# Eight-core hybrid block: four weight slabs issued ahead of eight others, two gate slabs used earlier, one split moved

## The chip, the cores and the metric

The kernel runs on all 8 cores of one Trainium2 chip (cores 0 to 3 are one die, 4 to 7 the other). Every core computes 64 of the 512 tokens; there is no exchange between cores. The metric is the device time of the slowest core in microseconds (us).

## The reference

```python
xn = rmsnorm(h, norm_mix_g[l])
proj = xn @ w_in[l] + b_in[l]
lru_x, lru_g, q, k, v, g_lru, g_attn = jnp.split(proj, IN_OFFSETS, axis=-1)
y_lru = rglru_branch(lru_x, lru_g, ...)      # conv, gates, scan over the tokens
y_attn = sliding_window_attention(q, k, v, attn_sinks[l])
merged = (jax.nn.sigmoid(g_lru) * (y_lru @ w_o_lru[l])
          + jax.nn.sigmoid(g_attn) * (y_attn @ w_o_attn[l]))
h = h + merged @ w_out[l]
hn = rmsnorm(h, norm_ffn_g[l])
h = h + peer_ffn(hn, ...)    # top 16 of 128*128 experts per head, 8 heads; rows of peer_u and peer_v gathered
```

The model width is 1024, everything is float32, and each token picks 8 x 16 experts, whose rows (4 KB each in two tables) are gathered from memory.

## The kernel before

**Weights as slabs.** All dense weights are stored in memory as slabs of 128 x 1024 float32 (512 KB). `SLAB_ORDER` lists 84 of them: `lru` 0 to 7 (the input projection of the recurrence, one slab for one tile of 128 channels), `kv`, `q`, `lru_g`, `g_lru`, `g_attn`, `o_attn`, `o_lru`, `out` and the query projections `pq0` to `pq3` of the expert stage. SyncE (SP) issues one transfer for each slab, in that order, on one queue.

**Where they land.** 75 slabs go into `ring`, a buffer of 17 places; the slab with ring index n needs the place of index n - 17. A place comes free when TensorE has used the slab (semaphore `slab_used`, counted through all slabs but `lru`), or, for an `lru` slab, when VectorE has split it (`w_lo_ready`). By this count `o_attn` 4 takes the place of `lru` 7, `o_attn` 5 and 6 those of `g_lru` 4 and 5, `out` 0 and 1 those of `g_lru` 6 and 7, and `out` 2 and 3 those of `g_attn` 0 and 1. The other nine slabs (`EARLY`: `o_attn` 7 and `o_lru` 0 to 7) land in memory that the recurrence stage uses before: `o_attn` 7 waits for tile 6 of the recurrence projection (`lru_done` 7), the eight `o_lru` slabs for tile 7 (`lru_done` 8). Because SP works in order, a slab that has to wait holds back all behind it.

**The recurrence stage.** For each of 8 tiles, ScalarE rounds the slab (`upper`, line 461), VectorE subtracts (`lower`, line 687: the "split"), TensorE multiplies the rounded part (line 1182) and the rest (line 1158), then VectorE normalises (`raw`), ScalarE does the first convolution tap (line 497), VectorE the other three (`taps`, line 752), TensorE the gates (`lru_gates`, line 1193), and then come `gate_product`, `decay`, `square`, `root` and `scan`. The order of all this on each engine is written out by hand, with attention and the other projections (`folded`, line 1204) put in between. `softmax_shift` (lines 829 to 837) and `softmax_norm` (844 to 848) stand between the steps of VectorE; TensorE waits for the latter (`probs_ready`) before it transposes the probabilities (line 1291). `y_half` (line 856) hands the recurrence's result to TensorE in two halves, for the `o_lru` slabs.

**The stage behind it.** TensorE multiplies by `o_lru` and `out` (line 1322), then by `pq0` (line 1383). From the scores of this first query VectorE picks experts (`expert`, line 1013), and GpSimd (POOL) issues 128 gathers (8 batches, two tables, 8 each; line 437) of 128 rows of 4 KB, on a second queue; a gather waits for the landing of the eighth before it. VectorE forms dot products (line 1101), TensorE the weighted sums (line 1426).

Of the kernel before, what the change touches and what calls it, by code (L numbers as in the profile page):

```python
# [28 lines left out]
KB = D // P  # L29
# [29 lines left out]
SLAB_ORDER = (  # L59
    [("lru", 0), ("lru", 1)] + [("kv", i) for i in range(4)]  # L60
    + [("q", 0), ("q", 1), ("lru", 2), ("q", 2), ("q", 3), ("lru", 3)] + [("q", i) for i in range(4, 8)]
    + [("lru", 4)] + [("lru_g", i) for i in range(4)] + [("lru", 5)] + [("lru_g", i) for i in range(4, 8)]
    + [("lru", 6)] + [("g_lru", i) for i in range(4)] + [("lru", 7)] + [("g_lru", i) for i in range(4, 8)]
    + [(n, i) for n in ("g_attn", "o_attn", "o_lru", "out") for i in range(8)]
    + [(f"pq{r}", i) for r in range(4) for i in range(4)])
SLAB = {key: i for i, key in enumerate(SLAB_ORDER)}

EARLY = [("o_attn", 7)] + [("o_lru", i) for i in range(8)]
RING_SLABS = [key for key in SLAB_ORDER if key not in EARLY]

FOLDED_ORDER = [key for key in SLAB_ORDER if key[0] != "lru"]
DONE = {name: i + 1 for i, (name, _) in enumerate(FOLDED_ORDER)}
# [40 lines left out]
class Steps:  # L113
# [5 lines left out]
    def do(self, instruction):  # L119
        instruction.then_inc(self.sem, 1)  # L120
        self.n += 1
        return self.n
# [4 lines left out]
    def chain(self, instruction):  # L127
        self.wait(self.do(instruction))


def released(i):

    name, n = RING_SLABS[i]
    return ("split", n + 1) if name == "lru" else ("used", FOLDED_ORDER.index((name, n)) + 1)


def build(nc, x_t, x_own, real, slabs, gates_w, sub_keys, vecs, rows, mats, lates, late_halves,
          u_emb, v_emb, out):
    with ExitStack() as ctx:
# [119 lines left out]
        def cols(name, n):  # L259
            return vec[:, VEC[name]:VEC[name] + n]  # L260
# [67 lines left out]
        def upper_ready(m):  # L328

            return (second_hi_ready, 1) if m == 1 else (w_hi_ready, max(m, 1))  # L330
# [9 lines left out]
        def rows_of(i):  # L340
# [9 lines left out]

            return place(RING_SLABS[slot - RING])

        def place(key):

            return early[EARLY.index(key)] if key in EARLY else ring[:, RING_SLABS.index(key) % RING, :]

        def loaded(key):

            if key in EARLY:
                return early_ready[EARLY.index(key)], 16  # L360
            turn, n = divmod(RING_SLABS.index(key), RING)
            return slab_ready[n], 16 * (turn + 1)
# [10 lines left out]
        @block.sync  # L373
        def _(sp):
            sp.dma_start(row_pair, rows.rearrange("(h t) n -> h t n", h=2)[:, 0, :]).then_inc(row_loaded, 16)
            sp.dma_start(pair_eye, late_halves[:, EYE:EYE + P]).then_inc(row_loaded, 16)
            sp.dma_start(real_pair, real[0:2, :]).then_inc(row_loaded, 16)
            sp.dma_start(vec[:], vecs).then_inc(vec_loaded, 16)
            for i, key in enumerate(SLAB_ORDER):
                if i == SLAB["pq0", 0]:  # L380

                    sp.wait_ge(gated, KB)
                    sp.wait_ge(square_ready, KB)
                    sp.dma_start(h1[:], x_own).then_inc(h1_loaded, 16)
                    sp.dma_start(keys[:], sub_keys).then_inc(keys_loaded, 16)
                if key in EARLY:

                    sp.wait_ge(lru_done, KB - 1 if EARLY.index(key) == 0 else KB)
                    if EARLY.index(key) == 0:
                        sp.dma_start(bias_rows, late_halves).then_inc(halves_loaded, 16)  # L390
                    elif EARLY.index(key) == 1:
                        sp.dma_start(gain_rows, lates.rearrange("(h t) n -> h t n", h=2)[:, 0, :])\
                            .then_inc(halves_loaded, 16)
                elif RING_SLABS.index(key) >= RING:

                    what, n = released(RING_SLABS.index(key) - RING)
                    sp.wait_ge(w_lo_ready if what == "split" else slab_used, n)
                sp.dma_start(place(key), slabs[i]).then_inc(loaded(key)[0], 16)
                if i == 0:
                    for k in range(KB):  # L400
                        sp.dma_start(ib[:, k, :], x_t[:, k, :]).then_inc(x_loaded[k], 16)
                if i == 1:
                    sp.dma_start(mat[:], mats).then_inc(mat_loaded, 16)
                if i == SLAB["lru", 2]:
                    sp.dma_start(gw[:], gates_w).then_inc(gw_loaded, 16)
            sp.wait_ge(out_ready, 1)
            sp.dma_start(out, hn[:]).then_inc(out_stored, 16)
            sp.wait_ge(out_stored, 16)
# [232 lines left out]
        def _(dve):  # L641
# [42 lines left out]
            def lower(m):  # L684

                dve.wait_ge(*upper_ready(m))
                v.tensor_tensor(w_lo[:, m % 2, :], place(("lru", m)),
                                w_hi[:, m % 2, :].bitcast(F32), ALU.subtract).then_inc(w_lo_ready, 1)

            def gate_product(m):  # L690

                dve.wait_ge(gate_sig, m + 1)
                v.scalar_tensor_tensor(out=ib[:, m, :], in0=ib[:, m, :], scalar=1.0, in1=xc[:, m % PLACES, :],
                                       op0=ALU.add, op1=ALU.mult).then_inc(gated, 1)
# [53 lines left out]
            def taps(m):  # L748

                dve.wait_ge(tap_ready, m + 1)  # L750
                for k in range(3):
                    ins = v.scalar_tensor_tensor(out=xc[:, m % PLACES, :], in0=lru_in[:, k:k + T],  # L752
                                                 scalar=col("conv_w", 8 * k + m), in1=xc[:, m % PLACES, :],
                                                 op0=ALU.mult, op1=ALU.add)
                    if k < 2:
                        chain(ins)
                ins.then_inc(conv_ready, 1)
# [67 lines left out]
            def softmax_shift():  # L825
                top, shift = stats[:, 2, :], stats[:, 3, :]
                dve.wait_ge(scores_ready, 1)
                for b in range(2):
                    do(v.tensor_tensor(sc[:, 4 * b:4 * b + 4, :].rearrange("p j (c k) -> p j c k", c=2),
                                       bank[4 + b][:].rearrange("p (j c k) -> p j c k", j=4, c=2),  # L830
                                       cols("key_bias", 2).unsqueeze(1).unsqueeze(3)
                                       .to_broadcast([P, 4, 2, OWN]), ALU.add))
                step.wait()
                chain(v.tensor_reduce(top, sc[:], X, ALU.max))
                chain(v.tensor_tensor(top, top, cols("sinks", SCORES), ALU.max))
                do(v.tensor_tensor(shift, cols("sinks", SCORES), top, ALU.subtract))
                do(v.tensor_tensor(sc[:], sc[:], top.unsqueeze(2).to_broadcast([P, SCORES, NEAR]), ALU.subtract))
                step.wait()
                dve.sem_inc(shifted, 1)
# [61 lines left out]
            lower(6)  # L901
            taps(5)
            softmax_shift()
            gate_product(4)
            scan(0)
            softmax_norm()

            raw(6)
            lower(7)
            taps(6)  # L910
            gate_product(5)
            scan(1)
# [232 lines left out]
        def _(pe):  # L1145
            mm = nc.tensor.matmul

            def slab(key):
                pe.wait_ge(*loaded(key))
                return place(key)  # L1150
# [45 lines left out]
            def folded(name, x, ks=range(KB)):  # L1196

                if ks[0] == 0 and READ[name] > 2:

                    pe.wait_ge(sum_read, READ[name] - 2)  # L1200
                for k in ks:
                    w = slab((name, k))
                    for h in range(2):
                        last = mm(bank[BANK[name]][OWN * h:OWN * (h + 1), :], x(k), w[:, HALF * h:HALF * (h + 1)],  # L1204
                                  start=(k == 0), stop=(k == KB - 1))
                    last.then_inc(slab_used, 1)
# [78 lines left out]
            lru_tile(6)  # L1285
            lru_gates(5)
            folded("g_lru", own, second_half)
            pe.wait_ge(probs_ready, 1)
            for b in range(2):
                for j in range(4):  # L1290
# [14 lines left out]
                last = nc.tensor.transpose(bank[5][:, P * j:P * (j + 1)], lru_g[:, P * j:P * (j + 1)], ident)  # L1305
            last.then_inc(gelu_turned, 1)
            lru_gates(6)
            folded("g_attn", own, range(5))
            lru_gates(7)
            folded("g_attn", own, range(5, KB))  # L1310
            pe.wait_ge(ya_ready, 1)
            folded("o_attn", lambda k: ya_t[:, k, :])

# [260 lines left out]
```

## Time and profile before

| | |
|---|---|
| median of 3 runs | 386.31 us (386.21 to 387.92) |
| profiled execution: its own time | 384.13 us |
| its span (core 5, the slowest) | 382.3 us |
| spans of the cores | 374.7 to 382.3 us |
| bytes read from memory, slowest core | 115.33 MB, 302 GB/s over the span |
| TensorE, VectorE, ScalarE, GpSimd busy | 67%, 59%, 29%, 37% |

The span runs from the first to the last instruction of the slowest core; its own time is 1.8 us longer, which lies around the span. In the page's second part the span is cut in 40 equal slices of 9.56 us. A digit there is a busy share in tenths, and the DMA share is the mean over the core's 16 DMA engines.

### The profile page before, as it was taken

The page shows a single profiled execution, that of the slowest core. Times are in us where ns is not written, and L with a number is a line of the kernel's source. Part 1 is how long each engine was busy: PE and PEld are TensorE (multiplying, and loading weights), DVE is VectorE, ACT ScalarE, POOL GpSimd, SP SyncE. Part 2 cuts the span into 40 slices and gives each one's busy share as a digit, 9 for nine tenths or more (in the row PEclk, how much of TensorE's full clock was granted, in tenths as well). Part 3 has the DMA queues.
Part 4 walks back from the last instruction along what each step waited for, and adds up shares of the span by engine and source line. Part 5 has one row for each costly group of instructions (what it writes and reads, how often), then busy time and mean ns, then how long its engine had stood idle before and what let it go on. Part 6 is the DMA issues. An engine that isn't in the chain of part 4 may idle for free.

```text
span 382.3 us, 3682 instructions; the slowest of 8 cores (374.7 to 382.3 us)
## 1 busy us (share of the span) xinstructions
PE 257.2 (67%) x1250; PEld 119.0 (31%) x1250; DVE 223.9 (59%) x516; ACT 109.8 (29%) x176; POOL 140.3 (37%) x132
## 2 busy tenths in 40 slices
PE   8899999999999989855740830912725507309095
PEld 3584555555734556633200100200101102002031
DVE  1697588959999326545947037855078572460730
ACT  4742588696698103403110001100001100000000
POOL 0000000000000000756667457666476566675840
PEclk9999999999999888855675665765765955958779
DMA  6999999996799999999999999999999999999993
GB/s 111 341 325 336 327 324 330 332 320 192 184 313 334 328 334 333 294 335 306 337 311 304 309 270 287 299 328 317 319 308 303 330 324 331 327 305 328 304 331 145
DMA packets 32584, 115.85 MB, mean 303 GB/s; under 512 B 3626, under 2 KB 3884, under 8 KB 32434
## 3 DMA queue, kind: packets, MB, share of 16 engines
q0 software_dynamic: 18432, 67.12, 55.0%
q1 hardware_dynamic: 14132, 48.49, 40.0%
q8 instruction: 10, 0.16, 0.2%
q14 instruction: 10, 0.08, 0.1%
HBM read 115.33 MB, written 0.26 MB: 302 GB/s over the span
## 4 chain that ended last, share of the span: by engine, by line
DMA 44%; PE 33%; issue 10%; POOL 9%; DVE 2%; ACT 1%; POOLq 0%; DVEq 0%
DMA ring<-v_emb,expert 10%; PE bank L1204 9%; DMA rows_in<-u_emb,expert 9%; DMA rows_early<-u_emb,expert 7%; PE bank L1182 7%; DMA rows_early<-v_emb,expert 6%; DMA ring<-u_emb,expert 6%; DMA ring<-slabs 5%; POOL rows_in L437 4%; PE bank L1158 3%; POOL ring L437 3%; PE bank L1227 2%; PE bank L1193 2%; PE bank L1217 2%; PE bank L1167 2%
## 5 line engine op out<-in xcount | busy, mean ns | idle before, releaser
L437 POOL DMA_INDIRECT rows_in<-u_emb,expert x21 | 19.9, 947 | 159.9 <-DVE expert L1013 151.8
L1426 PE MATMUL bank<-ring,w_sel 128*64 128x512 f32 x100 | 34.3, 815 | 42.5 <-DVE w_sel L1115 38.3
L1101 DVE CUSTOM_DVE_ANT_0 ring<-ring,x_wide 128x1024 f32<-128x1024 f32 x26 | 31.9, 1225 | 46.4 <-DMA ring<-u_emb,expert 45.8
L617 ACT ACTIVATE acts<-dots 128x8 f32<-128x8 f32 x8 | 1.7, 208 | 154.9 <-DVEq L1104 154.9
L1426 PE MATMUL bank<-rows_early,w_sel 128*64 128x512 f32 x64 | 22.1, 815 | 33.7 <-DVE w_sel L1115 30.3
L1426 PE MATMUL bank<-rows_in,w_sel 128*64 128x512 f32 x76 | 23.1, 735 | 24.1 <-DVE w_sel L1115 21.5
L1101 DVE CUSTOM_DVE_ANT_0 rows_in<-rows_in,x_wide 128x1024 f32<-128x1024 f32 x21 | 25.7, 1226 | 21.2 <-DMA rows_in<-u_emb,expert 20.8
L437 POOL DMA_INDIRECT ring<-u_emb,expert x26 | 24.3, 936 | 24.0 <-DMA ring<-v_emb,expert 8.7
L437 POOL DMA_INDIRECT ring<-v_emb,expert x25 | 29.6, 1183 | 9.6 <-issue 7.2
L1204 PE MATMUL bank<-ring,xg_near 128*64 128x512 f32 x128 | 29.2, 599 | 0.0
L1426 PEld LDWEIGHTS bank<-ring,w_sel 128*64 128x64 f32 x100 | 7.3, 176 | 70.4 <-DVE w_sel L1115 42.4
L437 POOL DMA_INDIRECT rows_in<-v_emb,expert x19 | 24.3, 1278 | 11.5 <-issue 4.2
L1383 PE MATMUL bank<-ring,after_lower 128*64 128x128 f32 x256 | 21.3, 331 | 7.9 <-DMA ring<-slabs 7.9
L437 POOL DMA_INDIRECT rows_early<-v_emb,expert x16 | 20.8, 1302 | 11.2 <-DMA rows_in<-u_emb,expert 9.3
L1182 PE MATMUL bank<-x_hi,w_hi 128*128 128x512 f32 x56 | 22.5, 401 | 0.0
L1182 PE MATMUL bank<-x_lo,w_hi 128*128 128x512 f32 x56 | 21.9, 391 | 0.0
L1383 PEld LDWEIGHTS bank<-ring,after_lower 128*64 128x64 f32 x256 | 18.1, 168 | 11.4 <-DMA ring<-slabs 7.0
L1426 PEld LDWEIGHTS bank<-rows_early,w_sel 128*64 128x64 f32 x64 | 4.9, 174 | 50.1 <-DVE w_sel L1115 32.2
L752 DVE SCALAR_TENSOR_TENSOR xc<-lru_in,vec,xc 128x512 f32<-128x512 f32 x24 | 18.0, 750 | 2.4 <-ACT xc L497 1.8
L1426 PEld LDWEIGHTS bank<-rows_in,w_sel 128*64 128x64 f32 x76 | 5.3, 159 | 40.4 <-DVE w_sel L1115 23.0
L1101 DVE CUSTOM_DVE_ANT_0 rows_early<-rows_early,x_wide 128x1024 f32<-128x1024 f32 x9 | 11.0, 1226 | 7.5 <-DMA rows_early<-u_emb,expert 7.3
L1204 PEld LDWEIGHTS bank<-ring,xg_near 128*64 128x64 f32 x128 | 8.5, 136 | 20.1 <-issue 20.1
(269 smaller groups left out, 473.7 us busy)
## 6 DMA issues: line engine op xcount, KB each, us to landing
ring<-slabs SPq DMA_DIRECT2D x75, 512.0 KB, 17.0
rows_early<-slabs SPq DMA_DIRECT2D x8, 512.0 KB, 11.4
ib<-x_t SPq DMA_DIRECT2D x8, 256.0 KB, 8.0
keys<-sub_keys SPq DMA_DIRECT2D x1, 1024.0 KB, 18.6
gw<-gates_w SPq DMA_DIRECT2D x1, 512.0 KB, 16.1
rows_wide<-slabs SPq DMA_DIRECT2D x1, 512.0 KB, 8.8
ring<-u_emb,expert POOLq DMA_INDIRECT x26, 12.2
ring<-v_emb,expert POOLq DMA_INDIRECT x25, 12.5
```

The lines of the kernel that those rows point to most:

```text
L437: pool.indirect_dma_start(rows_of(i), None, (u_emb, v_emb)[table], bass.IndirectOffsetOnAxis(expert[:, r, GROUPS * h2 + g:GROUPS * h2 + g ...
L752: ins = v.scalar_tensor_tensor(out=xc[:, m % PLACES, :], in0=lru_in[:, k:k + T], scalar=col("conv_w", 8 * k + m), in1=xc[:, m % PLACES, :] ...
L1101: v.tensor_tensor_reduce(slot, slot, x_wide[:], 1.0, 0.0, ALU.mult, ALU.add, dots[:, batch % 2, g:g + 1]).then_inc(dot_done, 1)
L1158: last = mm(bank[m % 2][:], w_lo[:, m % 2, cols_of(k)], x_hi[:, k, :], start=False, stop=(k == KB - 1))
L1167: mm(bank[0][:], w_hi[:, 0, cols_of(k)], x_part[:, k, :], start=(k == 0 and x_part is x_hi), stop=False)
L1182: mm(bank[m % 2][:], w_hi[:, m % 2, cols_of(k)], x_part[:, k, :], start=(k == 0 and x_part is x_hi), stop=False)
L1193: last = mm(bank[2 + g][to, :], gw[at, g, m, :], xc[at, m % PLACES, :], start=True, stop=True)
L1204: last = mm(bank[BANK[name]][OWN * h:OWN * (h + 1), :], x(k), w[:, HALF * h:HALF * (h + 1)], start=(k == 0), stop=(k == KB - 1))
L1217: last = mm(bank[BANK["kv"]][:], xg_near[:, k, :], w, start=(k == 0), stop=(k == KB - 1))
L1227: mm(bank[ROW_BANK + c][:, 0:n], pair_eye, row_pair[:, HALF * c:HALF * c + n], start=True, stop=True)\
L1383: last = mm(bank[QUERY_BANK[r % 2][p]][OWN * h:OWN * (h + 1), 0:P], hg_t[:, TURNED[4 * half_k + n], :], w[:, P * (2 * n + h):P * (2 * n + ...
L1426: last = mm(bank[OUT_BANK][OWN * h:OWN * (h + 1), :], w_sel[:, batch % 2, g, :], rows_of(i)[:, HALF * h:HALF * (h + 1)], start=(batch == 0 ...
```

## The change

Three edits. In SP's order, `out` 0 to 3 move from behind the eight `o_lru` slabs to a place ahead of them (their places in memory stay). On TensorE, `g_attn` 0 and 1 are multiplied ahead of the transposes of the probabilities and of recurrence tile 7, instead of behind the gates of tile 6; the later `g_attn` pieces are cut 2 to 5 and 6 to 7, instead of 0 to 4 and 5 to 7. On VectorE, `lower(7)` moves from behind `raw(6)` to behind `softmax_shift`.

```diff
+AHEAD = [("out", i) for i in range(4)]
+ISSUE_ORDER = [key for key in SLAB_ORDER if key not in AHEAD]
+ISSUE_ORDER[ISSUE_ORDER.index(("o_lru", 0)):ISSUE_ORDER.index(("o_lru", 0))] = AHEAD
...
-            for i, key in enumerate(SLAB_ORDER):
+            for key in ISSUE_ORDER:
+                i = SLAB[key]
...
             softmax_shift()
+            lower(7)
             gate_product(4)
             scan(0)
             softmax_norm()
 
             raw(6)
-            lower(7)
             taps(6)
...
             folded("g_lru", own, second_half)
+            folded("g_attn", own, range(2))
             pe.wait_ge(probs_ready, 1)
...
             lru_gates(6)
-            folded("g_attn", own, range(5))
+            folded("g_attn", own, range(2, 6))
             lru_gates(7)
-            folded("g_attn", own, range(5, KB))
+            folded("g_attn", own, range(6, KB))
```

SP's queue, from `o_attn` 4 (the first row) to the query slabs; before:

```order
L398 DMA ring<-slabs 128x1024 [waits w_lo_ready]
L398 DMA ring<-slabs 128x1024 [waits slab_used] x2
L390 DMA after_lower<-late_halves 2x896 [waits lru_done]
L398 DMA rows_wide<-slabs 128x1024
L392 DMA rows_wide<-lates 2x768 [waits lru_done]
L398 DMA rows_early<-slabs 128x1024
L398 DMA rows_early<-slabs 128x1024 [waits lru_done] x7
L398 DMA ring<-slabs 128x1024 [waits slab_used] x8
L384 DMA h1<-x_own 128x512 [waits square_ready,gated]
L385 DMA keys<-sub_keys 128x2048
L398 DMA ring<-slabs 128x1024 [waits slab_used] x16
```

and with the change, where the lines are five higher:

```order
L403 DMA ring<-slabs 128x1024 [waits w_lo_ready]
L403 DMA ring<-slabs 128x1024 [waits slab_used] x2
L395 DMA after_lower<-late_halves 2x896 [waits lru_done]
L403 DMA rows_wide<-slabs 128x1024
L403 DMA ring<-slabs 128x1024 [waits slab_used] x4
L397 DMA rows_wide<-lates 2x768 [waits lru_done]
L403 DMA rows_early<-slabs 128x1024
L403 DMA rows_early<-slabs 128x1024 [waits lru_done] x7
L403 DMA ring<-slabs 128x1024 [waits slab_used] x4
L389 DMA h1<-x_own 128x512 [waits square_ready,gated]
L390 DMA keys<-sub_keys 128x2048
```

The `after_lower` and `rows_wide<-lates` rows are small tables (7 and 6 KB), `rows_wide<-slabs` is `o_attn` 7, `rows_early` the eight `o_lru` slabs, and the ring rows behind them `out`. Four ring slabs that wait for TensorE's use of others now stand ahead of the row that waits for recurrence tile 7.

VectorE between `softmax_shift` and the taps of tile 6 (`ib<-ib,xc` with `gate_sig` is the gate product, `sc` the probabilities, `lru_in` the normalised tile 6, `w_lo` the split); before:

```order
L693 SCALAR_TENSOR_TENSOR ib<-ib,xc 128x512 [waits dve_step,gate_sig]
L769 TENSOR_TENSOR rb<-rb,carried 128x7 [waits square_ready]
L771 TENSOR_TENSOR ib<-ib,xc 128x512 [waits root_ready,dve_step]
L772 SCALAR_TENSOR_TENSOR ib<-rb,ib 128x512 [waits dve_step]
L844 TENSOR_REDUCE stats<-sc 128x8 [waits exp_ready]
L846 TENSOR_TENSOR stats<-stats 128x8 [waits sink_ready,dve_step]
L847 RECIPROCAL stats<-stats 128x8 [waits dve_step]
L848 TENSOR_TENSOR sc<-sc,stats 128x1024 [waits dve_step]
L740 TENSOR_SCALAR lru_in<-unreal,vec 128x3 [waits conv_ready,lru_done]
L741 TENSOR_TENSOR lru_in<-bank0,inv_rms 128x512
L744 SCALAR_TENSOR_TENSOR lru_in<-unreal,vec,lru_in 128x7x3 [waits lru_read]
L687 TENSOR_TENSOR w_lo<-ring,w_hi 128x1024 [waits w_hi_ready]
```

and with the change:

```order
L842 TENSOR_TENSOR sc<-sc,stats 128x1024
L692 TENSOR_TENSOR w_lo<-ring,w_hi 128x1024 [waits dve_step,w_hi_ready]
L698 SCALAR_TENSOR_TENSOR ib<-ib,xc 128x512 [waits gate_sig]
L774 TENSOR_TENSOR rb<-rb,carried 128x7 [waits square_ready]
L776 TENSOR_TENSOR ib<-ib,xc 128x512 [waits root_ready,dve_step]
L777 SCALAR_TENSOR_TENSOR ib<-rb,ib 128x512 [waits dve_step]
L849 TENSOR_REDUCE stats<-sc 128x8 [waits exp_ready]
L851 TENSOR_TENSOR stats<-stats 128x8 [waits sink_ready,dve_step]
L852 RECIPROCAL stats<-stats 128x8 [waits dve_step]
L853 TENSOR_TENSOR sc<-sc,stats 128x1024 [waits dve_step]
L745 TENSOR_SCALAR lru_in<-unreal,vec 128x3 [waits conv_ready,lru_done]
L746 TENSOR_TENSOR lru_in<-bank0,inv_rms 128x512
```

The row `w_lo<-ring,w_hi`, the last shown of before, has moved up to the second row, ahead of the gate product, the scan and the softmax's second half; the taps of tile 6 now follow directly on `lru_in`.

TensorE from the last `g_lru` slab to the start of tile 7; before:

```order
L1204 MATMUL bank7<-ring,xg_near 64x512 [waits slab_ready1]
L1204 MATMUL bank7<-ring,xg_near 64x512
L1291 MATMUL bank4<-mat,sc 128x128 [waits probs_ready]
L1291 MATMUL bank4<-mat,sc 128x128 x3
L1291 MATMUL bank5<-mat,sc 128x128 x4
L1182 MATMUL bank1<-x_hi,w_hi 128x512 [waits w_hi_ready,lru_read]
L1182 MATMUL bank1<-x_lo,w_hi 128x512
```

and with the change:

```order
L1209 MATMUL bank7<-ring,xg_near 64x512 [waits slab_ready1]
L1209 MATMUL bank7<-ring,xg_near 64x512
L1209 MATMUL bank6<-ring,xg_near 64x512 [waits slab_ready2,sum_read]
L1209 MATMUL bank6<-ring,xg_near 64x512
L1209 MATMUL bank6<-ring,xg_near 64x512 [waits slab_ready3]
L1209 MATMUL bank6<-ring,xg_near 64x512
L1297 MATMUL bank4<-mat,sc 128x128 [waits probs_ready]
L1297 MATMUL bank4<-mat,sc 128x128 x3
L1297 MATMUL bank5<-mat,sc 128x128 x4
L1187 MATMUL bank1<-x_hi,w_hi 128x512 [waits w_hi_ready,lru_read]
L1187 MATMUL bank1<-x_lo,w_hi 128x512
```

The two slabs in bank 6 now stand between the last `g_lru` slab and the wait for the probabilities.

## Rows read from the trace of the kernel before

**Rows 1.** Page, part 2: DMA share in tenths and GB/s, 40 slices.

```profile
DMA  6999999996799999999999999999999999999993
GB/s 111 341 325 336 327 324 330 332 320 192 184 313 334 328 334 333 294 335 306 337 311 304 309 270 287 299 328 317 319 308 303 330 324 331 327 305 328 304 331 145
```

**Rows 2.** SP's waits, core 5: waited for, us in total, times, longest.

```profile
SPq L398 <- DVE w_lo L687: 40.9, 6, 11.7
...
SPq L383 <- DVE xc L762: 3.8, 1, 3.8
```

**Rows 3.** Windows, core 5: length, engines' busy, PE clock, DMA share, GB/s.

```profile
85.00:91.00 6.00, 6.00 (x30) 4.62 (x32) 5.71 (x10) 3.87 (x6) 0.00 (x0) 1.00 1.01 292
91.00:98.00 7.00, 7.00 (x40) 3.50 (x33) 6.82 (x11) 5.58 (x9) 0.00 (x0) 1.00 0.16 53
98.00:101.00 3.00, 3.00 (x15) 2.44 (x14) 2.88 (x5) 0.82 (x2) 0.00 (x0) 1.00 0.90 285
101.00:104.00 3.00, 3.00 (x32) 1.85 (x30) 2.95 (x6) 2.57 (x5) 0.00 (x0) 1.00 1.02 186
...
106.00:152.00 46.00, 43.90 (x328) 23.11 (x326) 27.67 (x66) 21.09 (x33) 0.00 (x0) 0.89 1.00 329
152.00:170.00 18.00, 12.20 (x146) 10.13 (x144) 9.33 (x34) 5.17 (x16) 11.37 (x11) 0.70 0.99 310
170.00:379.00 209.00, 97.47 (x314) 25.85 (x310) 107.93 (x254) 14.09 (x28) 128.70 (x118) 0.66 0.97 310
```

**Rows 4.** Timeline, SP: start, us, what. The first row spans a wait.

```profile
84.23 14.40 SPq L398 DMA_DIRECT2D ring<-slabs  x5
...
102.16 5.91 SPq L398 DMA_DIRECT2D rows_early<-slabs  x8
```

**Rows 5.** Timeline, VectorE, 89 to 100 us.

```profile
89.62 0.69 DVE L693 SCALAR_TENSOR_TENSOR ib<-ib,xc 128x512 f32<-128x512 f32 x1 [0.15 <-DVE sc L837]
...
95.96 0.24 DVE L744 SCALAR_TENSOR_TENSOR lru_in<-unreal,vec,lru_in 128x21 f32<-128x21 f32 x1
96.11 1.22 DVE L687 TENSOR_TENSOR w_lo<-ring,w_hi 128x1024 fp32r<-128x1024 f32 x1
97.25 2.32 DVE L752 SCALAR_TENSOR_TENSOR xc<-lru_in,vec,xc 128x512 f32<-128x512 f32 x3
```

**Rows 6.** Timeline, TensorE: four slabs, the end of tile 7, the last `o_lru`.

```profile
91.66 3.65 PE L1204 MATMUL bank<-ring,xg_near 128*64 128x512 f32 x16
...
95.25 1.09 PE L1291 MATMUL bank<-mat,sc 128*128 128x128 f32 x8
...
99.86 1.97 PE L1158 MATMUL bank<-x_hi,w_lo 128*128 128x512 f32 x8
...
128.44 1.28 PE L1322 MATMUL bank<-rows_early,y_t 128*64 128x256 f32 x8
```

**Rows 7.** Timeline, ScalarE: rounding of slab `lru` 7, first tap of tile 6.

```profile
85.10 1.07 ACT L461 ACTIVATE w_hi<-ring 128x1024 fp32r<-128x1024 f32 x1
...
96.23 0.82 ACT L497 ACTIVATE xc<-lru_in,tap_bias,vec 128x512 f32<-128x512 f32 x1 [1.33 <-DVE lru_in L744]
```

**Rows 8.** TensorE's waits, core 5, 117 to 153 us, as rows 2.

```profile
PE bank L1383 <- DMA ring<-slabs: 1.5, 2, 1.0
PE bank L1322 <- DVE y_t L856: 0.2, 1, 0.2
```

**Rows 9.** Line 398, issue at 120.7 us: landing (that of `pq0` 0).

```profile
DMA to landing us min/median/max: 19.5/19.5/19.5
```

**Rows 10.** Line 398, the last two issues, 143.6 and 144.7 us: landing.

```profile
DMA to landing us min/median/max: 25.8/26.7/27.6
```

**Rows 11.** GpSimd's longest wait, core 5.

```profile
POOL rows_in L437 <- DVE expert L1013: 151.8, 1, 151.8
```

**Rows 12.** Gathers of the first expert rows, issue 152.2 to 169.9 us: landing.

```profile
DMA to landing us min/median/max: 10.4/16.5/20.1
```

**Rows 13.** Page, part 6: a later group of gathers, median us to landing.

```profile
ring<-u_emb,expert POOLq DMA_INDIRECT x26, 12.2
```

## What I expect of the change, before it ran

> **What bounds the kernel now.** I read the page's slices first. The DMA engines are at nine tenths or more in every slice but the first, the last and the two from 86 to 105 us, which moved 192 and 184 GB/s where the neighbours moved 320 and 313 [rows 1]. TensorE is busy without a break there, so from its side nothing looks idle; the gap is in memory traffic. The cores differ in span by 7.6 us (374.7 to 382.3 us), so I work on core 5, which sets the time. The windows cut its gap finer: 53 GB/s from 91 to 98 us, 285 to 101 us, 186 to 104 us, against 329 GB/s from 106 to 152 us. Behind that the gathers run at 310 GB/s and a DMA share of 0.97 to the end [rows 3]. A kernel whose transfers are saturated from 106 us to its end, and whose bytes are fixed, ends earlier by about what the gap is filled with.
>
> Why the gap? SP's waits say it: of six waits for the split of an `lru` slab the longest is 11.7 us [rows 2]. The timeline puts it into one row, five slab issues that began at 84.23 us and ended at 98.63 us [rows 4]: `o_attn` 2 and 3 went out, then `o_attn` 4 waited for the place of `lru` 7, whose split ran at 96.11 us for 1.22 us [rows 5]. The rounded half had been there since 86.17 us [rows 7], so only the place in VectorE's order made it late. The second wait is that of `o_lru` 0, which may not go before tile 7 is through at 101.83 us [rows 6]; it went at 102.16 us [rows 4].
>
> **The split earlier.** Behind `softmax_shift` it starts at about 89.6 us, where the gate product starts now, and ends at 90.8 us [rows 5]. So `o_attn` 4 goes out 6.5 us sooner than now, at 97.3 us, while earlier transfers still run: the traffic is at 292 GB/s until 91 us [rows 3]. `o_attn` 5 and 6 need `g_lru` 4 and 5, used at 0.91 us each from 91.66 us (16 matmuls, four slabs, 3.65 us [rows 6]), so at 92.6 and 93.5 us. `o_attn` 7 needs only tile 6.
>
> **Four slabs ahead of `o_lru`.** `out` 0 and 1 need `g_lru` 6 and 7, used at 94.4 and 95.3 us. `out` 2 and 3 need `g_attn` 0 and 1, which by the second edit are used right behind, at 96.2 and 97.1 us. One slab is 0.524 MB, that is 1.6 us at 329 GB/s. Eight slabs (`o_attn` 4 to 7, `out` 0 to 3) are 12.8 us of traffic. They start at about 91.8 us and last until 104.6 us, and each is released (0.9 us apart) faster than one is moved (1.6 us). `o_lru` 0 waits for tile 7, which moves back by the two slabs ahead of it, 1.8 us, to 103.6 us. So the queue is dry for no more than a few tenths there.
>
> **The sum on the transfers.** Lost now against 329 GB/s: from 91 to 98 us 7 x (329 - 53) = 1.93 MB, 5.9 us; from 98 to 101 us 0.13 MB, 0.4 us; from 101 to 104 us 0.43 MB, 1.3 us; together 7.6 us [rows 3]. The first two come back, 6.3 us, less about 0.3 us for the start between 91 and 92 us. The third is a stretch in which the share is 1.02 and little arrives; a transfer of two partitions lies in it and stays, so I count nothing of it. Gain 6.0 us. Its bounds: 7.6 us if all comes back, and 4.5 us if the third stretch's loss appears again around 104 us beside the one I left standing, with some tenths of delay.
>
> **What VectorE pays.** The gate product, a scan and the softmax's second half come 1.2 us later, the probabilities too, which TensorE takes at 95.25 us now [rows 6] and could not before 96.4 us. It would wait for them, but now has 1.8 us of `g_attn` to do first: that wait costs nothing, and without that cover it would cost 1.1 us. Those two slabs were sent more than ten slabs ahead of `o_attn` 3, so they have landed. The split used to hide the first tap of tile 6 on ScalarE, 0.82 us between `lru_in` and the taps [rows 7]; it does no more. So the taps start at about 98.35 us instead of 97.25 us, and VectorE, without idle time worth the name until `y_half(1)`, is 1.1 us late from there on (between 0, if slack absorbs it, and 2.0 us, split and tap together). Queued behind are `raw(7)`, the last gate product, on which ScalarE's last decay waits, and the second half of `y_t`. There TensorE waits 0.2 us now [rows 8] and will wait 1.3 us. The pieces of `g_attn` move the gates of tile 7 by one slab, 0.9 us, inside the same delay.
>
> **What the stage behind gives back.** TensorE waits 1.5 us for `pq0` slabs [rows 8]; `pq0` 0 went at 120.7 us and landed 19.5 us later, at 140.2 us [rows 9]. With a stream 6 us ahead it lands at about 134 us, and both waits go. Plus 1.1, minus 1.5: the first experts are known at 151.8 us [rows 11], give or take half a microsecond. SP's own wait of 3.8 us for VectorE's last square, ahead of `pq0` [rows 2], moves back by the same 1.1 us, to 121 us. The last `out` slab, which lands now 5.4 us before `pq0` 0 (1.8 MB of small input, keys and that slab itself at 329 GB/s), at 134.8 us, will land at 128.8 us, so the queue doesn't dry up there.
>
> **Why the end follows.** If the first gather starts no sooner, the gain must come through a shorter common stretch. The last two slabs are issued at 143.6 and 144.7 us and take 25.8 to 27.6 us to land, so slabs are under way until about 171 us [rows 10], 19 us past the first experts. The first gathers take 16.5 us to land beside them, later ones 12.2 us [rows 12, 13]. Taking 6 us out of 19 leaves no hole. The Trainium skill, "DMA: Bandwidth & Descriptors", section on issuing engines, says that transfers started by different engines run on the same 16 DMA engines and interleave; by that rule a slab less is a gather sooner, and the slower early landings agree with it.
>
> So the span of 382.3 us becomes 376.3 us; its execution took 384.13 us, 1.8 us more, so 378.1 us. The median of the runs is 2.2 us above that execution; the same step from 386.31 us gives **380.3 us**.
>
> The Trainium skill, "HBM Reference", section "Access", says that two cores of a pair share a domain's bandwidth and that a core alone measures more. Were the gap of one core used by its neighbour, filling it would give less than its own ledger says. Here both have their gap in the same microseconds; no row of core 5 exceeds 341 GB/s in a slice, so I don't reduce the sum by it.
>
> **Rivals.**
> 1. The gap is filled, but the gathers' end hangs on their start and on the eight in flight, not on traffic. For it: 0.97 is not 1, and GpSimd issues one only when another has landed. Against it: the share stays there for 209 us. The gain would then be what the first eight gathers save beside fewer slabs, at most 16.5 - 12.2 = 4.3 us, and a third of it (6 of 19 us) 1.4 us: 384.9 us. Chance 0.10.
> 2. The queue runs dry twice more, around 92 us and 104 us, because releases and the start of a transfer come later than I add up. Gain 3.5 us, 382.8 us. Chance 0.11.
> 3. Slower. The four `out` slabs stand ahead of `o_lru` and the stream is not ahead, say because slab 4's place comes free late after all. Then every `o_lru` slab lands 4 x 1.6 = 6.4 us later than now. The last lands now 8 `out` slabs ahead of 134.8 us, at 122.0 us; it would land at 128.4 us, just when TensorE takes it, at 128.44 us [rows 6], so up to 0.5 us is lost there; VectorE's delay at its upper bound adds 2.0 us: 388.8 us. It decides if `pq0` 0 lands no sooner than 140.2 us. The split's place and length speak against it [rows 5]. Chance 0.05.
> 4. The change does nothing that can be measured: fill and delays cancel within half a percent, through a slower tail. Chance 0.04.
>
> **How the numbers follow.** The forecast, between 378.5 and 382 us (gain 7.6 us, the whole gap, less what the runs scatter, down to 4.5 us), has 0.70. Rival 2 lies next to it, rival 1 beyond. The range from 378.0 to 384.6 us leaves out rivals 3 and 4, half of rival 1 and a few parts of the forecast below 378. Half a percent, 1.9 us, is about what a measurement of this kernel tells from no change. Faster: 0.70 + 0.11 + 0.04 of rival 1 = 0.85; the same 0.10; slower 0.05.
>
> **What would show it.** In the changed profile: SP's longest wait for a split well under 11.7 us; the slices at 86 to 105 us near 300 GB/s; TensorE's wait for `y_t` up from 0.2 to about 1.3 us, its waits for `pq0` gone; the first experts within 0.5 us of 151.8 us; the first gathers landing sooner than in 16.5 us; gather traffic still at 310 GB/s, with an end 6 us earlier. I would be wrong if the share in the gather stage fell below 0.94, or if the slices at 86 to 105 us filled and the end did not move.

## The result, and the profile after

| | before | changed | ratio, 95% interval |
|---|---|---|---|
| first measurement, median | 386.26 us (385.77 to 387.92, 4 runs) | 381.29 us (380.09 to 382.66, 4 runs) | 0.988 (0.9849 to 0.991) |
| second, 11 and 6 runs | 386.34 us | 381.36 us | 0.9876 (0.9848 to 0.9903) |

The change makes the kernel 5.0 us faster, 1.2 to 1.3%. Some executions of any of these kernels are disturbed (the cores of a die at a lower granted clock, or the time more than 1.5% above the fastest), and all times and ratios here and below leave these out, which left of the first four experiments two executions of e1, one of e2, none of e3 and two of e4. The profiled execution took 380.32 us, with a span of 378.5 us on core 3, now the slowest. The page's second part of the changed kernel, the same two lines as [rows 1] (40 slices, now of 9.46 us):

```profile
DMA  6999999999999999999999999999999999999992
GB/s 109 351 317 329 338 324 316 331 319 281 278 328 330 334 345 306 300 301 318 319 279 312 301 319 311 316 323 318 326 327 307 329 305 332 316 318 288 289 371 81
```

The two slices that moved 192 and 184 GB/s now move 281 and 278. The windows of core 3, with the columns of [rows 3], say where that comes from and what is left:

```profile
85.00:91.00 6.00, 6.00 (x30) 4.62 (x32) 5.75 (x9) 3.75 (x5) 0.00 (x0) 1.00 0.98 298
91.00:98.00 7.00, 7.00 (x41) 2.52 (x36) 6.28 (x11) 4.69 (x7) 0.00 (x0) 1.00 0.86 232
98.00:101.00 3.00, 3.00 (x16) 2.50 (x14) 2.56 (x4) 1.30 (x3) 0.00 (x0) 1.00 1.01 318
101.00:104.00 3.00, 3.00 (x18) 2.26 (x19) 2.55 (x6) 2.27 (x3) 0.00 (x0) 1.00 1.02 317
...
106.00:152.00 46.00, 42.07 (x360) 22.96 (x356) 32.15 (x84) 23.50 (x40) 2.26 (x3) 1.00 0.99 329
152.00:170.00 18.00, 12.76 (x137) 10.03 (x138) 5.86 (x17) 4.30 (x13) 10.26 (x11) 0.72 0.99 298
170.00:375.00 205.00, 90.06 (x292) 22.81 (x288) 108.03 (x256) 13.85 (x28) 124.15 (x115) 0.70 0.96 309
```

From 91 to 98 us 232 GB/s instead of 53, from 101 to 104 us 317 instead of 186; the gather stage runs at the rate of before, 309 beside 310 [rows 3]. A part of the hole is still there, at 91 to 98 us. SP's waits and its timeline on the same core, as [rows 2] and [rows 4]:

```profile
SPq L403 <- DVE w_lo L692: 33.0, 6, 7.6
...
SPq L388 <- DVE xc L767: 9.4, 1, 9.4
...
SPq L397 <- PE bank L1163: 5.9, 1, 5.9
```

```profile
94.59 0.33 SPq L403 DMA_DIRECT2D rows_wide<-slabs  x1
94.96 2.81 SPq L403 DMA_DIRECT2D ring<-slabs  x4
...
104.03 4.88 SPq L403 DMA_DIRECT2D rows_early<-slabs  x8
```

The longest wait for a split fell from 11.7 to 7.6 us. SP now stands longer elsewhere: 5.9 us for tile 7 (until 103.7 us) and 9.4 us for VectorE's last square (until 121.4 us; before, this wait was 3.8 us). Neither costs bytes here, since in both cases slabs issued before are still under way: this core moves 344 GB/s from 104 to 106 us and 339 from 114 to 121 us. That is how such a row is to be read: a wait of the issuing queue counts only where the DMA share falls.

VectorE's timeline, as [rows 5], and TensorE's waits from 117 to 153 us, as [rows 8], both of core 3:

```profile
89.77 1.23 DVE L692 TENSOR_TENSOR w_lo<-ring,w_hi 128x1024 fp32r<-128x1024 f32 x1
90.92 0.68 DVE L698 SCALAR_TENSOR_TENSOR ib<-ib,xc 128x512 f32<-128x512 f32 x1
...
98.37 2.33 DVE L757 SCALAR_TENSOR_TENSOR xc<-lru_in,vec,xc 128x512 f32<-128x512 f32 x3 [0.89 <-ACT xc L502]
...
103.74 0.23 DVE L745 TENSOR_SCALAR lru_in<-unreal,vec 128x3 f32<-128x3 f32 x1 [0.38 <-PE bank L1163]
```

```profile
PE bank L1328 <- DVE y_t L861: 1.9, 1, 1.9
PE bank L1406 <- issue: 1.5, 1, 1.5
PE bank L1406 <- ACT q_pk L600: 0.2, 1, 0.2
PE bank L1415 <- ACT q_pk_t L607: 0.2, 1, 0.2
```

The split ran from 89.77 us, the taps waited 0.89 us for the first tap that had been hidden. TensorE's wait for `y_t` is 1.9 us, and no wait for a `pq0` slab is left. The first gathers of core 5 land sooner than before, in 13.8 us in the middle instead of 16.5 us [rows 12]:

```profile
DMA to landing us min/median/max: 10.0/13.8/16.5
```

### The profile page after: what moved, and what is told of

Its sections match the earlier page's. It is cut to its first block, busy times and chain, and to the rows that moved or that the text cites. A ratio compares the mean times of both kernels' runs of the same rounds, so it can differ in the third digit from the quotient of the medians.

```text
span 378.5 us, 3682 instructions; the slowest of 8 cores (372.2 to 378.5 us)
## 1 busy us (share of the span) xinstructions
PE 248.7 (66%) x1250; PEld 115.8 (31%) x1250; DVE 223.6 (59%) x516; ACT 109.8 (29%) x176; POOL 136.9 (36%) x132
## 4 chain that ended last, share of the span: by engine, by line
DMA 36%; PE 35%; issue 12%; POOL 10%; ACT 5%; DVE 3%; POOLq 0%; DVEq 0%; ACTq 0%
DMA ring<-v_emb,expert 10%; DMA rows_in<-u_emb,expert 8%; PE bank L1187 7%; PE bank L1209 6%; DMA rows_early<-v_emb,expert 6%; DMA rows_early<-u_emb,expert 4%; POOL rows_in L442 4%; DMA rows_rout<-u_emb,expert 4%; PE bank L1163 3%; DMA ring<-u_emb,expert 3%; PE bank L1432 3%; PE bank L1328 3%; POOL ring L442 3%; PE bank L1232 2%; POOL rows_early L442 2%
## 5 line engine op out<-in xcount | busy, mean ns | idle before, releaser
L1432 PE MATMUL bank<-ring,w_sel 128*64 128x512 f32 x100 | 32.3, 787 | 46.8 <-DVE w_sel L1120 26.0
L442 POOL DMA_INDIRECT rows_in<-v_emb,expert x19 | 22.4, 1177 | 13.7 <-issue 8.5
L442 POOL DMA_INDIRECT rows_early<-v_emb,expert x16 | 19.3, 1204 | 9.8 <-DMA rows_in<-u_emb,expert 5.9
L1389 PE MATMUL bank<-ring,after_lower 128*64 128x128 f32 x256 | 19.2, 294 | 5.2 <-issue 5.2
L1389 PEld LDWEIGHTS bank<-ring,after_lower 128*64 128x64 f32 x256 | 15.9, 147 | 8.5 <-issue 8.2
```

Of the source, the lines that this page charges most:

```text
L442: pool.indirect_dma_start(rows_of(i), None, (u_emb, v_emb)[table], bass.IndirectOffsetOnAxis(expert[:, r, GROUPS * h2 + g:GROUPS * h2 + g ...
L1389: last = mm(bank[QUERY_BANK[r % 2][p]][OWN * h:OWN * (h + 1), 0:P], hg_t[:, TURNED[4 * half_k + n], :], w[:, P * (2 * n + h):P * (2 * n + ...
L1432: last = mm(bank[OUT_BANK][OWN * h:OWN * (h + 1), :], w_sel[:, batch % 2, g, :], rows_of(i)[:, HALF * h:HALF * (h + 1)], start=(batch == 0 ...
```

## Experiments

The chips differ: the kernel before takes 386.3 us in the first measurement and beside e5 to e7, 381.7 us beside e8 to e11 and 380.5 us beside e12. So only ratios to the kernel before on the same chip are compared. e1 to e4, on one more chip, have no ratio; e2 to e4 were measured again as e10 to e12.

Besides the ratio the table has, from each run's profile, the mean over the eight cores of the traffic in two windows, the bytes by which 21 us and 44 us at those rates exceed those of before (also in us at 329 GB/s), and the mean time of the first experts. The traffic of before is that of the first measurement's chip in every row. One column more bears on the argument. The kernel's time is that of its slowest core, and which core that is changes from one execution to the next. The mean of the eight cores' spans is steadier (0.4 to 0.7 us of scatter between the executions of most kernels, 1.0 us in e8 and e6), and the column gives it less the same mean of the kernel before on the same chip. In the first measurement the kernel before has this mean for its profiled execution alone, 379.1 us beside 376.1 us of the changed kernel; that execution was 2.2 us faster than the median, so the row has no figure.

| kernel | 85 to 106 us | 106 to 150 us | bytes over before | first experts | mean span, less before's | ratio to before |
|---|---|---|---|---|---|---|
| before | 206 GB/s | 328 | 0 | 150.8 us | 0 | 1 |
| changed | 294 | 330 | 1.9 MB, 5.9 us | 149.0 | no figure | 0.988 (0.9849 to 0.991) |
| e5, changed again | 287 | 330 | 1.8 MB, 5.5 us | 149.8 | -5.2 us | 0.9876 (0.9848 to 0.9903) |
| e1, split alone | 221 | 328 | 0.3 MB, 1.0 us | 149.0 | -0.3 | none |
| e10, old slab order | 218 | 323 | 0.04 MB, 0.1 us | 149.9 | -0.1 | 1.0001 (0.9981 to 1.0021) |
| e11, `g_attn` back | 249 | 311 | 0.2 MB, 0.5 us | 150.0 | -0.5 | 1.0001 (0.9985 to 1.0018) |
| e12, split back | 201 | 332 | 0.05 MB, 0.2 us | 149.7 | -0.1 | 1.0003 (0.9981 to 1.0024) |
| e7, `o_attn` 7 first | 292 | 328 | 1.8 MB, 5.5 us | 151.4 | -5.2 | 0.9886 (0.983 to 0.9943) |
| e8, before, experts late | 205 | 330 | 0.07 MB, 0.2 us | 156.0 | -0.1 | 1.0062 (1.0025 to 1.0098) |
| e9, changed, experts late | 288 | 332 | 1.9 MB, 5.8 us | 150.9 | -5.7 | 0.9895 (0.9841 to 0.9949) |
| e6, changed, experts later | 287 | 329 | 1.8 MB, 5.4 us | 160.4 | +4.2 | 1.0174 (1.0122 to 1.0226) |

Bytes and mean span say the same: what a kernel moves more in the hole, it ends sooner by the mean of its cores (5.5 and 5.2 us in e5, 5.8 and 5.7 in e9, 0.5 and 0.5 in e11, 0.1 and 0.1 in e10, 0.2 and 0.1 in e12). e1's 1.0 and 0.3 us rest on two executions. Only e6, whose queue runs dry later, breaks this.

### Each edit undone alone

**The slabs in their old order (e2, e10).**

```diff
-            for key in ISSUE_ORDER:
+            for key in SLAB_ORDER:
```

> Only the order in which SP issues is undone; the split is early and g_attn 0 and 1 are used early. Ledger theory: o_attn 4 to 7 fill until about 99 us, then nothing may go until tile 7 ends at 103.6 us; mean rate from 85 to 106 us about 220 GB/s against 294 in the changed kernel and 206 before, gain over before 0 to 1.5 us, 384.8 to 386.3 us. If the slabs' order did not matter (the early split alone makes the gain), it would be at 381.3 us.

> The kernel of e2 once more, beside a kernel before in comparable runs: split early, g_attn 0 and 1 early, slabs in the old order. Its profile in e2 moved 210 GB/s from 85 to 106 us, hardly more than the 206 of before, with a hole from 98 to 104 us instead of one from 91 to 98. Ledger theory: a ratio of 0.996 to 1.001. If the order of the slabs did not matter: 0.988.

e2 has no ratio: one execution, 381.08 us, beside 379.95 and 381.44 us of before. e10 is as fast as before. Its windows on core 3 show a hole of the old size in a new place, 98 to 104 us, after `o_attn` 4 to 7 and until tile 7 is through:

```profile
91.00:98.00 7.00, 7.00 (x41) 2.92 (x35) 5.91 (x12) 5.12 (x8) 0.00 (x0) 1.00 0.88 260
98.00:101.00 3.00, 3.00 (x15) 2.46 (x14) 2.90 (x6) 0.97 (x3) 0.00 (x0) 1.00 0.37 130
101.00:104.00 3.00, 3.00 (x26) 2.34 (x25) 2.61 (x4) 2.16 (x3) 0.00 (x0) 1.00 0.01 5
```

**The `g_attn` slabs back (e3, e11).**

```diff
-            folded("g_attn", own, range(2))
             pe.wait_ge(probs_ready, 1)
...
-            folded("g_attn", own, range(2, 6))
+            folded("g_attn", own, range(5))
             lru_gates(7)
-            folded("g_attn", own, range(6, KB))
+            folded("g_attn", own, range(5, KB))
```

> g_attn 0 to 4 back behind the gates of tile 6; split early, out 0 to 3 ahead of o_lru. Ledger theory: out 0 and 1 still go at 94 to 95 us, out 2 waits for g_attn 0, used at about 106 us, and holds back all o_lru slabs. Six slabs cover 91 to about 102 us, then the queue is dry until about 107 us. TensorE waits 1.1 us for the probabilities. Gain over before 1 to 3 us, 383.3 to 385.3 us. If the two slabs were only a cover for TensorE's wait, only that wait would be lost: 382.4 us.

> The kernel of e3 once more: g_attn 0 and 1 back behind the gates of tile 6. Its profile in e3 moved 221 GB/s from 85 to 106 us, with the hole at 101 to 106 us and some behind it; out 2 goes at 106 us and the o_lru slabs at 107.8 us. Ledger theory: gain over before 0.5 to 2.5 us, a ratio of 0.994 to 0.999. If the two slabs were only a cover for TensorE's wait of 1.1 us: 0.990 to 0.992.

e3 has no ratio; e11 is at 1.0001, below the gain that I had allowed it (by the mean of its cores it gains 0.5 us). The windows and SP's timeline of core 0 in e11 say why:

```profile
98.00:101.00 3.00, 3.00 (x15) 2.47 (x14) 2.90 (x6) 0.98 (x3) 0.00 (x0) 1.00 1.01 250
101.00:104.00 3.00, 3.00 (x27) 2.18 (x25) 2.93 (x6) 2.41 (x4) 0.00 (x0) 1.00 0.59 220
104.00:106.00 2.00, 2.00 (x15) 0.59 (x16) 2.00 (x4) 1.60 (x4) 0.00 (x0) 1.00 0.03 10
...
106.00:150.00 44.00, 41.66 (x344) 21.95 (x340) 28.29 (x67) 21.70 (x34) 0.00 (x0) 1.00 0.97 313
```

```profile
94.27 13.08 SPq L403 DMA_DIRECT2D ring<-slabs  x4
107.39 0.29 SPq L397 DMA_DIRECT2D rows_wide<-lates  x1
107.72 4.91 SPq L403 DMA_DIRECT2D rows_early<-slabs  x8
```

The four `out` slabs take 13 us to go out instead of 2.8 us, because the last two wait for `g_attn` 0 and 1, and the `o_lru` slabs go 3.7 us later than in the changed kernel. The hole reaches past 106 us, so the window up to there, which shows 249 GB/s in the mean over the cores, flatters this kernel; both windows together show 0.2 MB more than before. So the early use of the two slabs is not a cover alone. It is what lets `out` 2 and 3 go.

**The split back (e4, e12).**

```diff
             softmax_shift()
-            lower(7)
...
             raw(6)
+            lower(7)
             taps(6)
```

> The split back behind raw(6), now with g_attn 0 and 1 ahead on TensorE and out 0 to 3 ahead of o_lru. Ledger theory: nothing goes until 97.3 us, as before, so 5.9 us stay lost; but behind it eight slabs are free at once, and the loss from 98 to 104 us (1.7 us) may come back, since o_lru is not waited for. Gain 0.5 to 2 us, 384.3 to 385.8 us. VectorE is not late, so TensorE's wait for y_t is 0.2 to 0.6 us.

> The kernel of e4 once more: the split back behind raw(6), with g_attn 0 and 1 early and out 0 to 3 ahead of o_lru. Its profile in e4 moved 200 GB/s from 85 to 106 us, with the same hole from 91 to 98 us as before, and TensorE's wait for y_t was 1.9 us, not the 0.2 to 0.6 us that I had expected, since recurrence tile 7 is itself late by the two slabs ahead of it. Ledger theory: no gain over before, a ratio of 0.997 to 1.003. If the order of the slabs or the two early slabs made the gain by themselves: 0.988 to 0.993.

e4 took 380.04 and 380.34 us, beside 379.95 and 381.44 us of before; e12 is at 1.0003. Its core 0 has the old hole, 28 GB/s from 91 to 98 us:

```profile
91.00:98.00 7.00, 7.00 (x40) 2.92 (x35) 6.83 (x11) 4.94 (x9) 0.00 (x0) 1.00 0.07 28
98.00:101.00 3.00, 3.00 (x14) 2.47 (x14) 2.90 (x6) 1.53 (x3) 0.00 (x0) 1.00 0.92 255
```

In e4, with the split in its old place, I had expected TensorE to wait 0.2 to 0.6 us for `y_t`. It waited as long as in the changed kernel:

```profile
PE bank L1328 <- DVE y_t L861: 1.9, 1, 1.9
```

In e11, with the split early and the two `g_attn` slabs late, the same wait is 0.2 us on every core, and 1.0 to 1.1 us go to the probabilities instead. So the wait of 1.9 us comes with the two slabs, and the split's place adds nothing to it.

**The split alone (e1).** The old orders of slabs and of TensorE.

```diff
-            for key in ISSUE_ORDER:
+            for key in SLAB_ORDER:
...
-            folded("g_attn", own, range(2))
             pe.wait_ge(probs_ready, 1)
```

> Of the three edits only the split is moved; the order of the slabs and TensorE's order are those of before. Ledger theory (the end follows the bytes that the gap from 85 to 106 us is filled with): o_attn 4 to 7 go out from 91 us and are 6.4 us of traffic, then the queue is dry until o_lru 0 may go, at about 103 us, since tile 7 is 1.1 us later by the wait for the probabilities. So of the 7.6 us little is won, 0 to 1.5 us: 384.8 to 386.3 us. TensorE waits 1.1 us for the probabilities. Rival (the end follows the start of the gathers): first experts 1 to 2 us later than before, and a time of 387 to 388 us.

It took 378.81 and 380.88 us, beside 379.95 and 381.44 us of before: a difference of 0.9 us that two executions each can't tell from none. TensorE waited as expected for the probabilities:

```profile
PE bank L1388 <- DMA ring<-slabs: 1.9, 2, 1.5
PE bank L1405 <- issue: 1.4, 1, 1.4
PE bank L1296 <- DVE sc L853: 1.1, 1, 1.1
PE bank L1327 <- DVE y_t L861: 0.2, 1, 0.2
```

With 1.1 us for the probabilities and 0.2 us for `y_t`, TensorE loses 1.3 us in all in these two waits, 0.6 us less than the 1.9 us of the changed kernel.

### What the end hangs on

**The changed kernel again (e5).** Its file is unchanged.

> The changed kernel itself, timed once more beside the others. Ledger theory and rival alike: 1.0 to 1.5% under the kernel before, as in the first measurement (0.988).

The ratio is 0.9876, as the first time.

**The first experts made late (e6, e8, e9).** TensorE multiplies ten, six or three times more into a bank that the next transpose overwrites; nothing else is changed: ten in e6 and three in e9, in the changed kernel, and six in e8, in the kernel before.

```diff
             query_sums(0)
+            for _ in range(10):
+                mm(bank[TURN_BANK[0]][:], ident, row[:, 0:512], start=True, stop=True)
             query_turns(0)
```

> The changed kernel with ten more matmuls of 128 x 512 on TensorE ahead of the first query's transposes; their result is overwritten and nothing else is changed. At 0.45 to 0.56 us each the first experts come 4.5 to 5.6 us later, at about 154 us, while slabs are still under way until about 165 us. Ledger theory: no transfer engine goes idle, the end moves by 0 to 1.5 us against the changed kernel. Rival (the end follows the start of the gathers): it moves by 4.5 to 5.6 us, back to the time of before.

I had halved the price of such a matmul: ten took 8.85 us on a core at full clock and 10.79 us at 0.81. The mean time of the first experts moved from 149.8 to 160.4 us, past the end of the slabs (six of the eight cores had a mean granted clock of 0.79 to 0.80 in this profile). The ratio to the kernel before was 1.0174 (1.0122 to 1.0226), and the mean of the cores' spans 386.2 us beside 376.7 us in e5. The delay of 8.85 to 10.79 us was twice what the expectation compared, so e6 does not separate the theories, but it shows where the slabs run out. Windows of its core 0:

```profile
150.00:154.00 4.00, 4.00 (x8) 1.58 (x8) 0.00 (x0) 0.00 (x0) 0.00 (x0) 0.81 1.04 327
154.00:156.00 2.00, 2.00 (x5) 0.89 (x4) 0.00 (x0) 0.00 (x0) 0.00 (x0) 0.81 0.65 252
156.00:158.00 2.00, 1.59 (x5) 0.54 (x3) 0.37 (x2) 0.51 (x2) 0.00 (x0) 0.81 0.14 57
158.00:164.00 6.00, 5.84 (x72) 4.74 (x74) 4.76 (x29) 2.01 (x6) 1.08 (x1) 0.81 0.00 0
```

Alone, the slabs of the changed kernel end at about 155.5 us, some 5 us behind its first experts: that is all the cover left. Over the eight cores the traffic from 150 to 170 us was 184 GB/s, beside 306 GB/s in e5: 20 x 122 = 2.4 MB or 7.4 us, of the 8.2 us by which the mean of the cores' spans in this profile exceeds that in the profile of e5.

> The kernel before with six idle matmuls ahead of the first query's transposes, result overwritten. By the longer delay of e6 (10.8 us for ten at a granted clock of 0.81, 8.85 us at full clock) they cost 5.3 to 6.5 us, so the first experts come at about 157 us. The slabs of the changed kernel ran out at 155.5 us in e6; those of the kernel before should by the same bytes last to about 161 us. Ledger theory: no engine for transfers goes idle and the end moves by 0 to 1.5 us: a ratio of 1.000 to 1.004. Rival (the end follows the start of the gathers): 5.3 to 6.5 us later, a ratio of 1.014 to 1.017.

The six matmuls took 5.42 us at full clock; the first experts came 5.1 us later in the mean, and the time rose by a ratio of 1.0062 (1.0025 to 1.0098), 2.4 us (1.0 to 3.7). This is more than my bound of 1.5 us and less than half of what the rival asks. On core 3, the slowest of this profile, whose first experts came last (159.6 us), the queue did run thin:

```profile
150.00:158.00 8.00, 7.41 (x40) 3.59 (x40) 2.03 (x12) 1.68 (x6) 0.00 (x0) 1.00 0.98 310
158.00:162.00 4.00, 3.79 (x63) 3.31 (x60) 3.69 (x22) 1.78 (x6) 1.66 (x2) 1.00 0.85 270
162.00:174.00 12.00, 9.72 (x156) 8.45 (x150) 9.89 (x27) 7.21 (x23) 9.48 (x10) 1.00 0.97 281
```

Against 318 GB/s, its rate from 170 us on, these 16 us lack 4 x 48 + 12 x 37 = 0.64 MB, 2.0 us. But this is one core. Over all eight the traffic from 150 to 170 us was 318 GB/s (before 315), and the mean of the cores' spans did not move: 377.3 us, beside 377.5 us of before on this chip. What rose is the slowest core: in the three longest of the seven executions (385.57 to 386.72 us) core 5 or core 7 ended at 383.8 to 384.9 us, with a mean of 376.0 to 378.6 us over the eight. Three more executions, beyond the 1.5% (388.48 to 391.72 us, every core at a clock of 0.81 or more), look the same, so 2.4 us is rather too low for the slowest core. Starting the gathers 5.1 us later costs the average core nothing here, and in some executions costs a single core several us. Why that core is late, no profile shows.

> The changed kernel with three such matmuls, 2.7 to 3.2 us: first experts at about 152.8 us, slabs under way to 155.5 us. Ledger theory: against the changed kernel 0 to 1 us, so a ratio to the kernel before of 0.988 to 0.991. Rival: 2.7 to 3.2 us later than the changed kernel, a ratio of 0.995 to 0.996.

0.9895 (0.9841 to 0.9949): of the changed kernel's gain of 1.24% there remains 1.05%, on another chip. The point lies in the ledger's range, not in the rival's, but the interval reaches close to it, so the ratio alone settles nothing.

What does settle it is the table, and best by two kernels that ran on the same chip. e9 has its first experts at 150.9 us and e10 at 149.9 us. e9 starts its gathers 1.0 us later, and still its cores end 5.6 us sooner in the mean (371.8 beside 377.4 us), with 1.85 MB, 5.6 us of traffic, more moved by 150 us. e5 and e10, on two chips, have theirs at 149.8 and 149.9 us and differ by 1.25% in their ratios. A theory in which the end follows the start of the gathers has nothing to explain either with.

### An attempt at the rest of the hole

**`o_attn` 7 issued ahead of `o_attn` 5 (e7).**

```diff
+ISSUE_ORDER.remove(("o_attn", 7))
+ISSUE_ORDER.insert(ISSUE_ORDER.index(("o_attn", 5)), ("o_attn", 7))
```

> The changed kernel with o_attn 7, which waits only for recurrence tile 6, issued ahead of o_attn 5 instead of behind o_attn 6. Ledger theory: the changed kernel still loses, by the mean over its cores, 7 x (329 - 263) = 0.46 MB or 1.4 us between 91 and 98 us, because each slab goes out as its place is released and there is none in hand; with o_attn 7 in hand at 91 us the rate there rises to about 300 GB/s and the time falls by 0.5 to 1.2 us more. If that loss is the start-up of single transfers and not an empty queue, nothing changes.

On core 3 it went out at 91.3 us instead of 94.6 us, and the windows hardly moved: 274 GB/s in the mean over the cores from 91 to 98 us, beside 266 in e5, not 300. The share of those windows rose from 0.90 to 0.95. The ratio is 0.9886 (0.983 to 0.9943), not apart from e5's, so the expected 0.5 to 1.2 us did not come. One more slab in hand does not cure the loss that remains.

## Why the prediction was right, and where its terms were off

- **The bound and the main mechanism held.** Forecast 380.3 us, measured 381.29 us; a gain of 5.0 us for 6.0. Filling the hole gives the gain, and each of the three edits is needed: without any one of them the ratio is 1.000 (e10, e11, e12), because the hole moves instead of closing.
- **The sum on the transfers, first term, too large.** I gave back 6.3 us less 0.3 us for the stretch up to 101 us. From 91 to 98 us the cores now move 263 GB/s in the mean, so 7 x (329 - 263) = 0.46 MB, 1.4 us, stay lost, where I had left 0.3. Of the 0.4 us from 98 to 101 us only 0.1 us came back (283 to 292 GB/s in the mean). e7 shows that one more slab in hand doesn't cure it.
- **Third term, too small.** From 101 to 104 us I counted nothing back. The cores' mean went from 217 to 321 GB/s, 0.31 MB or 0.9 us. The small table that I held responsible went out at 101.87 us before, and the three 1 us windows from 101 us moved 224, 199 and 230 GB/s. Now it goes at 103.73 us, and the two behind it, from 104 us, move 293 and 315 GB/s. So the table alone does not make the loss. That this error nearly cancels the first term's is luck: the profile's ledger shows 5.9 us, in e5 5.5 us, for the 6.0 us of the sum.
- **From bytes to time, 5.0 us for 5.5 to 5.9.** I had set this one to one. The difference lies inside the interval of the ratio (0.9848 to 0.9903 is 3.7 to 5.9 us), so it is not a shown loss, and by the mean of the cores' spans e5 gains 5.2 us for its 5.5. I had set aside that a neighbour could use a core's gap, and no loss from it shows. (What the prediction takes from the Trainium skill, "HBM Reference", on two cores of a pair stands there in the section "Specifications (TRN2)".)
- **The wait for `y_t`: wrong size and wrong cause.** I carried the 1.1 us of the split and the tap through VectorE to `y_t` and expected TensorE to wait 1.3 us there; it was 1.9 us. The taps' wait for ScalarE, 0.89 us, is about the 0.82 us that I had read. But with the split back in its old place (e4, e12) the wait is 1.9 us too, and with the split early and the two `g_attn` slabs late (e1, e11) it is 0.2 us. So it is recurrence tile 7, late by the two slabs ahead of it, that makes it: in the changed kernel `raw(7)` waited 0.38 us for it. I had used that delay for SP's queue and left it out here.
- **The stage behind.** The waits for `pq0` are gone and the first gathers land sooner, as forecast. I expected the first experts on core 5 within half a microsecond of 151.8 us; there it was 148.3 us, at a mean granted clock of 0.837 instead of 0.787, and over all cores 149.0 us, in e5 149.8 us, instead of 150.8 us. As e9 beside e10 shows, this time does not set the end.
- **The cover of 19 us, too large.** I counted it to the landing of the last slabs beside the gathers, 19 us past the first experts, less 6. With the gathers held back (e6) the changed kernel's slabs end at 155.5 us, some 5 us past the first experts. The conclusion that no hole opens held, with far less to spare.
- **Rival 1** (the end hangs on the start of the gathers) falls as the cause of the gain, by e9 against e10 and by the unmoved mean of the cores in e8. A part stays open: in e8 the slowest core is later, 2.4 us in the time by the ratio, and it is not known whether by a queue run thin or by the gathers' own chain. **Rival 2**, a queue dry around 92 and 104 us, was half right: thin traffic at 91 to 98 us, hardly any lost at 104 us. **Rivals 3 and 4** did not happen.

Left open is why the traffic stays at 260 to 275 GB/s in the mean from 91 to 98 us (share 0.88 to 0.95). On every core of the changed kernel SP had issued `o_attn` 4 to 6, 1.57 MB, by 94.2 us, and from 91 to 94 us the cores moved 0.77 MB in the mean. So slabs were in hand, and they did not move faster.

## What to carry to other kernels

When the DMA engines are full everywhere but in one hole and run full to the end, count the bytes that the hole lacks and find what the issuing queue waits for there; the engines' own waits say nothing of it. A queue that issues in order needs every wait in the stretch removed at once: here three edits are worth 5 us together and at most half a microsecond if one is missing. Judge a fill over a window that reaches past the stretch, since a hole can move behind its edge, and check that the next stage starts before the stream ends, because here only 5 us were left. And where the time is that of the slowest of eight cores, look at the mean of their spans too: it showed half a microsecond in e11 that the time did not.

## What the runs showed that I had not expected

A window's DMA share can be near 1 while it moves less than a full stretch does. In e11, from 98 to 101 us, core 0 shows a share of 1.01 at 250 GB/s; before, 1.02 at 186 GB/s from 101 to 104 us [rows 3]; from 106 to 152 us a share of 1.00 went with 329 GB/s. Both lie next to a hole. And the added float32 matmuls of 128 x 128 by 128 x 512 cost 0.89 us each at full clock (8.85 us for ten), with two records of each in the trace (20 for ten); I had taken one record's spacing for the whole.
